# A two-layer decoder trunk: the third stretch of a unit's recurrence chain placed behind the gate projection

### What does this kernel compute?

```python
rkvz = jnp.einsum("pbtd,pde->pbte", xm[:4], w_rkvz)
...
def step(state, inp):
    rt, wt, kt, vt, kkt, at = inp
    sa = jnp.einsum("bhvk,bhk->bhv", state, -kkt)
    state = (state * wt[:, :, None, :] + sa[..., None] * (kkt * at)[:, :, None, :]
             + vt[..., None] * kt[:, :, None, :])
    return state, jnp.einsum("bhvk,bhk->bhv", state, rt)
...
out = (y * jax.nn.silu(z)) @ rw_w_out[j]
```

### What does the change do?

In every unit the third stretch moves from ahead of the gate projection to behind it, on the three engines alike. TensorE's order becomes stretch 0, key, stretch 1, receptance, gate, stretch 2, stretch 3. On ScalarE the stretch moves behind the evacuation of the receptance, the decays and the last mix slices; on VectorE behind the rates, the finish of the unit before, the bonus and those mix slices. The work itself is the same.

```diff
                 if pre:
                     key_sum(v + 2)
                     project(v + 2, PROJ_R, 0, KC)
-                quarter(v, 2)
                 if inv:
                     project(v + 1, PROJ_Z, 0, KC)
                 else:
                     pe.wait_ge(S["r_done"], 1 + v)
+                quarter(v, 2)
                 quarter(v, 3)
...
                 if second_:
                     mix(B, MIX_V, 0, 5)
-                quarter_act(v, 2)
                 if pre:
                     project_evac(v + 2, PROJ_R)
                     decays(v + 2)
...
                 if second_:
                     mix(B, MIX_V, 5, KC)
+                quarter_act(v, 2)
                 quarter_act(v, 3)
...
                 if second_:
                     mix(B, MIX_V, 0, 5)
-                rwkv_quarter(v, 2)
                 if pre:
                     rwkv_rates(v + 2)
...
                 if second_:
                     mix(B, MIX_V, 5, KC)
+                rwkv_quarter(v, 2)
                 rwkv_quarter(v, 3)
```

### Where does the old version spend its time?

The page is one execution under the profiler, slowest core; times in us unless marked ns, Lnnn a source line. Parts: engine busy times, 40 slices in busy tenths (PEclk is TensorE's granted clock), DMA queues, the critical chain, the costliest instruction groups (busy, mean ns, idle before and its releaser), DMA issues.

```text
span 3517.8 us, 80470 instructions
## 1 busy us (share of the span) xinstructions
PE 3287.1 (93%) x35338; PEld 1993.8 (57%) x35338; DVE 1604.8 (46%) x3443; ACT 1313.9 (37%) x2492; POOL 222.4 (6%) x345
## 2 busy tenths in 40 slices
PE   2899999999999978999999999999999999999998
PEld 1455565456455534666666566656566656566663
DVE  7245254435534544444554344455244455344432
ACT  0333344333433344333444233454233354234332
POOL 0010001010001000000000000000000000000000
PEclk8899999999999988999999999999999989999999
DMA  8231322222234131112011212112211111121111
GB/s 335 73 97 49 118 87 86 91 86 66 73 97 121 49 103 38 40 39 63 26 51 56 91 39 63 33 39 66 82 45 56 46 33 63 62 68 40 39 55 50
DMA packets 275861, 247.53 MB, mean 70 GB/s; under 512 B 16252, under 2 KB 251960, under 8 KB 272952
## 3 DMA queue, kind: packets, MB, share of 16 engines
q1 hardware_dynamic: 273208, 233.99, 21.0%
q0 software_dynamic: 2304, 8.39, 0.7%
HBM read 217.17 MB, written 25.18 MB: 69 GB/s over the span
## 4 chain that ended last, share of the span: by engine, by line
PE 79%; DVE 11%; ACT 4%; DMA 3%; issue 2%; SPq 1%; DVEq 0%; ACTq 0%; another core or an unknown queue 0%
PE bank L693 21%; PE bank L547 15%; PE bank L662 10%; PE bank L779 4%; PE bank L792 4%; PE bank L788 3%; PE bank L544 3%; DVE xm L1573 3%; PE bank L576 2%; DVE arena L1637 2%; PE bank L704 2%; DMA xm<-in_ada_w 2%; PE bank L834 1%; DVE arena L1647 1%; PE bank L824 1%
## 5 line engine op out<-in xcount | busy, mean ns | idle before, releaser
L693 PE MATMUL bank<-xm,wring 128*128 128x512 f32 x2048 | 934.5, 605 | 0.8 <-ACT arena L1116 0.8
L693 PEld LDWEIGHTS bank<-xm,wring 128*128 128x128 f32 x2048 | 383.8, 192 | 475.4 <-issue 462.3
L547 PE MATMUL bank<-arena,wring 128*128 128x512 f32 x1280 | 580.0, 593 | 12.9 <-ACT xm L981 5.1
L547 PEld LDWEIGHTS bank<-arena,wring 128*128 128x128 f32 x1280 | 231.1, 190 | 257.0 <-issue 245.9
L662 PE MATMUL bank<-wring,yT 128*128 128x512 f32 x776 | 338.4, 597 | 11.4 <-DVE yT L1696 5.4
L1162 ACT COPY arena<-bank 128x256 f32<-128x256 f32 x256 | 96.4, 377 | 443.1 <-PE bank L792 443.1
L662 PEld LDWEIGHTS bank<-wring,yT 128*128 128x128 f32 x776 | 147.6, 191 | 198.2 <-issue 181.8
L1852 POOL COPY r_Q<-ident 128x512 f32<-128x512 f32 x160 | 98.1, 613 | 1993.6 <-PE bank L792 1991.6
L1677 DVE COPY arena<-bank 128x64 f32<-128x64 f32 x256 | 57.3, 224 | 352.2 <-PE bank L824 346.4
L792 PE MATMUL bank<-arena,r_Q 64*64 64x32 f32 x5120 | 203.4, 223 | 0.0
L779 PE MATMUL bank<-arena 64*64 64x32 f32 x5120 | 192.2, 222 | 1.2 <-DVE arena L1661 1.1
(11 more groups left out here) (278 smaller groups left out, 5102.8 us busy)
## 6 DMA issues: line engine op xcount, KB each, us to landing
wring<-in_rw_w_rkvz SPq DMA_DIRECT2D x128, 512.0 KB, 4.0
wring<-in_ev_w_in SPq DMA_DIRECT2D x96, 512.0 KB, 5.4
xm<-in_ada_w SPq DMA_DIRECT2D x16, 1536.0 KB, 12.0
wring<-in_ev_w_out SPq DMA_DIRECT2D x32, 512.0 KB, 5.3
wring<-in_rw_w_out SPq DMA_DIRECT2D x32, 512.0 KB, 5.3
layer_input<-arena SPq DMA_DIRECT2D x4, 2052.0 KB, 7.7
wring<-layer_input SPq DMA_DIRECT2D x16, 513.0 KB, 7.0
xm<-in_x POOLq DMA_DIRECT2D x16, 512.0 KB, 5.4
```

The costliest lines, as they stand in the source:

```text
L547: mm = pe.matmul(pj[:, :], w[:, k, :], hT[:, k, 1:1 + TB], start=(k == 0), stop=(k == KC - 1))
L693: mm = pe.matmul(bank[1 if m == PROJ_Z else 0][:, :], w[:, k, :], xmv[MIX_OF[m]][:, k, :], start=(k == 0), stop=(k == KC - 1))
```

### What were the times without the change?

| | |
|---|---|
| median of three runs | 3513.66 us (3507.13 to 3515.06) |
| profiled execution: time, span | 3519.59 us, 3517.8 us |
| TensorE matmul busy | 3287.1 us, 93% of the span |
| VectorE busy | 1604.8 us, 46% |
| ScalarE busy | 1313.9 us, 37% |
| TensorE's mean granted clock | 0.972 of full speed |
| share of the chain that ended last | TensorE 79%, VectorE 11%, ScalarE 4% |

### What was predicted before the run?

The prediction took TensorE to bound the kernel where the change acts. About 0.2 us saved and about 0.3 us lost a unit made about +0.1 us, over 31 units +3 us, rounded to 3515 us, no change; range 3503 to 3530.

### Did it help?

The edit cost 0.56% of the run time.

The changed kernel took 3540.24 us (median of 13 runs, 3526.84 to 3547.28) against 3519.98 us of the kernel before in the same series (13 runs, 3507.13 to 3531.31). The ratio is 1.0056, 95% interval 1.0044 to 1.0068: slower by about 20 us. The profiled executions, 3519.59 us before and 3547.28 us after, lie 27.7 us apart.

The account below looks back on a forecast made before the run.

Parts of the forecast that it names:

- The forecast for a plain unit: Receptance and gate run together save about 0.2 us; TensorE's wait for chunk 5's state ahead of chunk 6 adds about 0.3.
- the 3 us of the forecast: Net cost of the move over 31 units, at about +0.1 us a unit; rounded to no change.
- their stall would move ahead of chunk 4: In the three units with extra mix slices, TensorE's stall of about 5 us moves to chunk 4, nearly the same length.
- about 5 us of low clock behind this stall: In the kernel before, the clock reads 0.76 for 22 us behind the extra mix slices' stall, about 5 us lost.
- The sum: About 0.2 us saved and 0.3 lost a unit, net +0.1, over 31 units +3 us, rounded to 3515 us.
- The rival named: Strongest way to a slower time: the clock lowered in more units, 3534 us; slower had a chance of 0.28.
- stalls at a new place: TensorE stalls at a new place could lower the clock in more units; four more falls of 5 us, 3534 us.
- the long tail: Four chunks of small matmuls at a unit's end could lower the clock in more units, the other reason for 3534 us.

### Why was the prediction wrong?

**The cause.** Moving the third stretch behind the gate projection made the kernel slower by 0.56% (20 us) because of six of its 32 units. In these, VectorE has slices of the next block's token mix to do ahead of the stretch. With the stretch in its new place the slices hold up its first chunk: TensorE stood 7.1 us there in place of 0.6 and 5.3 us at two chunks (units with eleven slices), or 1.5 to 1.8 in place of 0.4 to 0.6 us (units with the value slices). The stall itself grew by little over 1 us a unit, while unit 13, with eleven slices, grew by 6.3 us and unit 14, with the value slices, by 4.8. The larger part is what comes with the stall: TensorE's granted clock fell to half, 1.2 GHz in place of 2.4, while four chunks of small matmuls were still to run, where before there were two or, in the units with the value slices, no fall in the tail at all. With the stretch moved in the 26 other units alone the kernel took 3520.5 us (ratio 1.0008, interval 0.9996 to 1.0020); moved in the three units with the value slices alone it lost 0.28%, in the three with eleven slices alone 0.22%. With the move kept in every unit and the value slices done before the stretch had to wait for them, the tail ran at full clock and the kernel took 3523.1 us in place of 3540.2.

**What held.** The forecast for a plain unit was 0.2 us saved by running the two projections together and 0.3 us lost because nothing hides the state update between chunks 5 and 6. Measured were 0.21 us saved, a wait of 0.24 us at chunk 6, and a unit that grew from 57.54 to 57.65 us. The move in all units but the six cost 0.08%, which cannot be told from nothing, as the 3 us of the forecast could not. About 6 of the 25 us between the 3515 us of the forecast and the 3540 measured are not the change's: the forecast started from 3513.66 us, the median of three runs, where 13 runs of the same kernel gave 3519.98.

**What failed: the units with mix slices were priced at nothing.** The prediction said that their stall would move ahead of chunk 4 "with nearly the same length", and charged no time for it. The length was nearly right, 7.1 us for 5.3 and 0.6; the price was not. The prediction had itself read about 5 us of low clock behind this stall in the kernel before, but kept that figure although two more chunks would stand behind it. In these units a stall cost its length plus the stretch at half clock that came with it, and that depended on the work behind it. In unit 13, chunks 4 to 7 of the changed kernel ran at a clock of 0.50, from 2300.8 to about 2315 us; in the kernel before the fall came when only two chunks were left, and full clock was back at about 2300.5 us, 4 us behind the stall. Adding up windows of 1 us over the second layer, TensorE spent about 110 us at half clock before and 147 us after in the two profiled executions. If work takes at most twice as long at half clock, half of the 37 us more, about 18 us, is the most that this can have cost, of 27.7 us between them; six stalls that grew by some 1.2 us each and 0.1 us in each plain unit come near the rest.

**What was left out: the units with the value slices.** The sum took plain units and the three with eleven slices. It did not look at the unit after each, where VectorE does three slices between the bonus and the stretch. VectorE's list there in the kernel before shows them (unit 14; TensorE's right-hand side of chunk 6 for comparison):

```profile
2368.79 2.07 DVE L1573 SCALAR_TENSOR_TENSOR xm<-wring,PB,xm 128x512 f32<-128x512 f32 x3
2370.78 0.21 DVE L1677 COPY arena<-bank 128x64 f32<-128x64 f32 x1
...
2369.63 0.27 PE L824 MATMUL bank<-Mall,arena 64*64 64x64 f32 x2
```

The slices end at about 2370.8 us, and the copy for chunk 6, whose right-hand side is begun at 2369.63 us, follows at 2370.78 without a wait of TensorE that the profile lists. In the changed kernel the same work must be done ahead of chunk 4, its start is still tied to the end of the receptance, and the copy came at 2381.12 us, 2.9 us behind the start of the right-hand side (2378.24), where a plain unit takes 0.4. These units were the larger half of the loss.

**The rival named was the right one.** Clock falls from "stalls at a new place" in more units were the strongest way to a slower time, with four more falls of 5 us and 3534 us. The trace after has three new falls and longer ones in two of three other places. The fault was to give a slower time only 0.28, and to name the long tail as an equal reason: the tail alone, in the plain units, kept the clock at 1.00.

The Trainium skill, "TensorE: Matmul & The Clock Gate", Part 1, says that "the default state is throttled, and activity releases the throttle", with 1.2 and 2.4 GHz as the two levels. The traces agree: stretches read 0.50 or 1.00, and each new or longer fall came in or behind a stall.

**What stays open.** How long one fall lasts varies, behind stalls of the same length too; the runs do not show what sets it. How much of the loss in these units is the stall and how much the clock was read from the traces, and was not separated by a run. In the units with eleven slices no run took the stall away, so that it causes the longer fall there is read from the trace alone. And doing the value slices earlier gave back 17 us, where moving the stretch in those units alone had cost 10; in that trace two of the three units with eleven slices were also 5 us shorter than in the changed kernel's, and the third 3 us longer; whether that is chance is not known.

### What carries over to other kernels?

Before stretches are put side by side, list on the other engines everything that the moved stretch will wait for, in each kind of unit and not only in the plain one: the few units with extra work decided this case. Here waits that grew by little over 1 us cost 4.5 us a unit on average (27.2 us in six units): look at the granted clock behind a wait, and at how much work stands there. If the order of TensorE is wanted, move the elementwise work that holds it up to where TensorE does not wait for it, as the value slices were here.

### What did the runs show of the hardware?

A short stall can be followed by a fall of the clock, and need not be. In units 6, 14 and 22 of the changed kernel, and of the kernel with the stretch moved in these units alone, TensorE waited 1.5 to 1.8 us amid chunks of 64 x 64 matmuls; all six waits were followed by a drop from 1.00 to 0.50, for 3 to 14 us. With the wait gone and the same matmuls in the same order it stayed at 1.00 in the tails of all three units. In the kernel before, waits of 0.4 to 0.6 us at the same chunk were not followed by a fall, though only two chunks, and not four, stood behind them there.

Between these lies a wait of 0.91 us in stretch 1 of units 7, 15 and 23, which every kernel has. In the six traces it stands 18 times, and two of these were followed by a fall of about 10 us. Unit 7 in the kernel before, and in the kernel after, with the 10 us behind the wait:

```profile
1859.65 0.33 PE L834 MATMUL bank<-arena 64*64 64x64 f32 x4 [0.91 <-DVE arena L1677]
1860.00:1870.00 10.00, 10.00 (x149) 7.82 (x146) 3.57 (x10) 3.13 (x6) 0.61 (x1) 0.51 0.01 2
...
1871.86 0.33 PE L834 MATMUL bank<-arena 64*64 64x64 f32 x4 [0.91 <-DVE arena L1677]
1872.00:1882.00 10.00, 10.00 (x163) 6.58 (x162) 4.19 (x13) 5.52 (x8) 0.62 (x1) 1.00 0.02 5
```

So one execution does not tell whether a short wait is safe; what decides it these runs do not show.
